# One input queue, redealt PSUM banks and interleaved cross attention in a two-layer decoder step on eight cores

## What was changed

The inputs `mem`, `xk`, `prm`, `con`, `xw` and `rope_t` are no longer loaded through ScalarE's queue but through SyncE's, between the weight units. Four memory units instead of three precede `rk`. PSUM banks are dealt anew in the memory units, the wide products and the keys. In cross attention the first half's scores are issued ahead of the sample's query; each half's probabilities are made and turned before the next step of the sample; the first three fills get a bank each.

```diff
-MEM_FIRST = 3
+MEM_FIRST = 4
+        def wide_bank(t):
+            return t if t < len(WIDE["rk"][0]) else (t - len(WIDE["rk"][0])) % WIDE_BANKS
+        key_banks = (3, 0, 5, 2)
+        def value_bank(l, half):
+            return 4 if l == 0 and half == 0 else 6
         def bank_of_memory(l, c):
-            return 3 if l and c in CROSS_MEM else 6 + c % 2
+            if l:
+                return (3, 0, 1)[c] if c in CROSS_MEM else 6 + c % 2
+            return 4 + (c + 2) % 4 if c < MEM_FIRST else 6 + c % 2
...
             for n in range(len(STREAM)):                       # SyncE
+                if n < 2:
+                    load(memr[:, 4 * n:4 * n + 4, :], a["mem"][:, 4 * n:4 * n + 4, :], f"ld_m{n}")
+                elif n == 2:
+                    load(prm[:, :], a["par"], "ld_prm")
+                    x_load(0)
+                elif n == 4:
+                    x_load(1)
+                elif n == 5:
+                    x_load(2)
+                elif n == 6:
+                    x_load(3)
+                    load(con[:, :], a["con"], "ld_con")
+                elif n == 7:
+                    load(xw[:, :, :], a["xw"], "ld_xw")
+                    load(rope_t[:, :, :, :], a["rope_t"], "ld_rt")
                 if BEFORE[n] is not None:
                     slot_free(*STREAM[BEFORE[n]])
...
                     if l and c in CROSS_MEM:                   # TensorE, memory_unit
-                        pe.wait_ge(ss("mk_ev"), KC + c)
-                    elif c >= 2:
+                        pe.wait_ge(ss("mk_ev"), KC)
+                        pe.wait_ge(ss("xs_k"), MT)
+                    elif l or c >= MEM_FIRST:
                         pe.wait_ge(ss("mk_ev"), KC * l + c - 1)
...
-                        if half == 0:
+                        if half == 0 and l == 0:
+                            pe.wait_ge(ss("wide_ev"), len(WIDE["rk"][0]))
+                        elif half == 0 or l == 0:
                             pe.wait_ge(ss("mk_ev"), KC * l + KC)
...
-                            if kk == 0 and t >= WIDE_BANKS:     # token_major
+                            if kk == 0 and t in (4, 5):
+                                pe.wait_ge(ss("mk_ev"), MEM_FIRST)
+                            if kk == 0 and t > 6 + WIDE_BANKS - 1:
                                 pe.wait_ge(ss("wide_ev"), t - WIDE_BANKS + 1)
                             elif kk == 0 and t == 6:
+                                pe.wait_ge(ss("wide_ev"), len(WIDE["rk"][0]))
+                            elif kk == 0 and t == 10:
                                 pe.wait_ge(ss("mv_ev"), 2)
...
-            pe.wait_ge(ss("wide_ev"), len(TARGETS))             # keys
             for h in range(H):
                 if h >= 2:
                     pe.wait_ge(ss("sk_ev"), h - 1)
+                elif h == 0:
+                    pe.wait_ge(ss("wide_ev"), TARGET["sv", 4] + 1)
+                else:
+                    pe.wait_ge(ss("wide_ev"), len(TARGETS))
...
-            pe.wait_ge(ss("sk_ev"), H)
+            pe.wait_ge(ss("sk_ev"), 2)
             query_tile(0)
...
+                scores(0)                                      # TensorE, cross
                 pe.wait_ge(ss("xs_q"), l + 1)
                 for c in range(KC):
                     ins = mm(ps[:, c // 4, (c % 4) * P:(c % 4 + 1) * P], qxl[:, c, :], ident, start=True, stop=True)
                 ins.then_inc(ss("xs_qb"), 1)
-                scores of both halves, then the turn of cst, then fill(0, 2), then the turns of both halves
+                scores(1)
+                turned(0)
+                if l == 0:
+                    fill(0, 1)
+                pe.wait_ge(ss("xs_z"), l + 1)
+                for m in range(MT):
+                    ins = pe.transpose(ps[0:H, 2, m * P:(m + 1) * P], cst[:, m * H:(m + 1) * H], ident)
+                ins.then_inc(ss("xs_t"), 1)
+                if l == 0:
+                    fill(1, 1)
+                turned(1)
...
             for c in range(KC):                                # ScalarE
                 square_x(c)
                 high_x(c)
                 if c % 2 == 0:
                     hi("rk", c // 2)
-                elif c // 2 < MEM_FIRST:
-                    memory_out(0, c // 2)
-                if c == 1:
-                    load(xw[:, :, :], a["xw"], "ld_xw")
-                    load(rope_t[:, :, :, :], a["rope_t"], "ld_rt")
+                elif c // 2 < 2:
+                    memory_out(0, c - 1)
+                    memory_out(0, c)
...
-                    if l == 0 and t:                           # ScalarE, cross
-                        hi("mem1", 2)
...
                 if l == 0:
                     memory_out(1, 0)
+                    hi("mem1", 2)
                     memory_out(1, 1)
-                    hi("mem1", 3)
...
+                largest(0)                                     # VectorE, cross
                 dve.wait_ge(ss("xs_qb"), l + 1)
                 dve.wait_ge(ss("ld_cm"), 32 * (l + 1))
                 for m in range(MT):
                     tt(cmk[:, m, :]..., ps[:, 0:2, :], ALU.mult, ss("xs_k"))
-                largest(0), the sum of cmk into cst, largest(1)
+                probabilities(0)
+                largest(1)
+                dve.wait_ge(ss("xs_k"), MT * (l + 1))
+                dve.tensor_reduce(cst[:, 0:MT * H], ..., AXX, ALU.add).then_inc(ss("xs_z"), 1)
+                probabilities(1)
                 dve.wait_ge(ss("xs_t"), 2 * l + 1)
                 dve.tensor_reduce(cst[0:H, 16:17], ps[0:H, 2, 0:MEM], AXX, ALU.max, negate=True)
-                probabilities(0), probabilities(1)
```

More of the change, by code:

```diff
@@ L419, in slot_free, with load, x_load @@
                     sp.wait_ge(tile_done, TILE[name, c] + 1)
+            def load(dst, src, name):
+                sp.dma_start(dst, src).then_inc(ss(name), 16)
+            def x_load(i):
+                load(xk[:, 2 * i:2 * i + 2, :], a["xk"][:, 2 * i:2 * i + 2, :], f"ld_x{i}")
             for n in range(len(STREAM)):
+                if n < 2:
[13 more added lines that the diff above has]
+                    load(rope_t[:, :, :, :], a["rope_t"], "ld_rt")
                 if BEFORE[n] is not None:
@@ L599, in memory_unit @@
                             for m in range(MT):
-                                ins = mm(ps[:, 6 + m, :], x[:, 2 * kk + k2, m * P:(m + 1) * P],
+                                ins = mm(ps[:, value_bank(l, half) + m, :], x[:, 2 * kk + k2, m * P:(m + 1) * P],
                                          w[:, k2 * 512:(k2 + 1) * 512], start=kk == 0 and k2 == 0 and n == 0,
@@ L623, in token_major @@
                                 for n, (x, w) in enumerate(((xh, w_h), (xl, w_h), (xh, w_l))):
-                                    ins = mm(ps[:, t % WIDE_BANKS, :], x[:, k, tok(c):tok(c) + P],
+                                    ins = mm(ps[:, wide_bank(t), :], x[:, k, tok(c):tok(c) + P],
                                              w[:, k2 * 512:(k2 + 1) * 512], start=k == 0 and n == 0,
@@ L701, in _ @@
                         for g in range(3):
-                            ins = mm(ps[:, 3 * (h % 2) + g, 0:XG], w[:, k * P:(k + 1) * P],
+                            ins = mm(ps[:, key_banks[h] + g, 0:XG], w[:, k * P:(k + 1) * P],
                                      x[:, k, g * XG:(g + 1) * XG], start=k == 0 and n == 0,
@@ L922, in cross, with scores @@
                     product(f"wq{l}", c, rhs, width, ready if c == 0 else None)
[L925 to L932, removed]
+                def scores(t):
                     for h in range(H):
@@ L940, in cross, with turned @@
                     ins.then_inc(ss("x_s"), 1)
[L942 to L948, removed]
+                def turned(t):
                     pe.wait_ge(ss("x_p"), 2 * l + t + 1)
@@ L955, in cross @@
                     ins.then_inc(ss("x_tr"), 1)
+                if l == 1:
+                    pe.wait_ge(ss("mv_ev"), 4)
+                scores(0)
+                pe.wait_ge(ss("xs_q"), l + 1)
+                for c in range(KC):
+                    ins = mm(ps[:, c // 4, (c % 4) * P:(c % 4 + 1) * P], qxl[:, c, :], ident, start=True, stop=True)
+                ins.then_inc(ss("xs_qb"), 1)
+                scores(1)
[9 more added lines that the diff above has]
+                turned(1)
                 pe.wait_ge(ss("xs_p"), l + 1)
@@ L979, in cross @@
                 pe.wait_ge(ss("x_oev"), 4 * (l + 1))
+                if l == 0:
+                    pe.wait_ge(ss("mk_ev"), KC + len(CROSS_MEM))
                 for c in range(KC):
@@ L1069, in step @@
                 act.wait_ge(ss("act_step"), steps[0])
[L1071 to L1080, removed]
             def table(name):
@@ L1110, in memory_out @@
                     half = (c - KC) // 4
-                    fn(mv[:, :, half * 512:(half + 1) * 512], ps[:, 6:8, :], ACT.Copy, ss("mv_ev"))
+                    b = value_bank(l, half)
```

(22 more changed lines are left out.)

## The computation

```python
# layer 0: hp = rmsnorm(xp, g_mix[0])
rq, rk, rv, rg, sq, sk, sv = split(hp @ w_in)    # retention and stick-breaking attention
# each layer l: the memory's keys and values (outputs too), then cross attention
mk = mem_prompt @ xa_wk[l]
mv = mem_prompt @ xa_wv[l]
q = (rmsnorm(xp, g_cross[l]) @ xa_wq[l])
p = softmax(einsum('bthd,bmhd->bhtm', q, mk) * HD_X ** -0.5)
xp = xp + einsum('bhtm,bmhd->bthd', p, mv) @ xa_wo[l]
# the sample xs likewise, against cache_mem_k[l] and cache_mem_v[l]; then a gated FFN per layer
```

## Baseline

| | before |
|---|---|
| time, median of 3 runs | 912.6 us (910.69 to 913.79) |
| the profiled execution's own time | 907.57 us |
| its span, slowest core | 905.8 us (cores 896.8 to 905.8) |
| TensorE busy | 850.1 us, 94% |
| VectorE, ScalarE, GpSimd busy | 41%, 30%, 18% |
| chain that ended last | PE 83%, DMA 9%, DVE 3%, ACT 2% |
| memory traffic in the first two slices of 22.6 us | 269 and 295 GB/s |
| `xk`, four loads of 1,026 KB, issue to landing | 24.8 us median |
| granted TensorE clock, mean of the span | 0.976 |

### Profiler output for the unedited kernel

One profiled execution on the slowest core, in us unless ns is written; L12 is line 12 of the kernel. 1 busy time (PEld: TensorE's weight loads), 2 busy tenths in 40 slices (PEclk: granted clock), 3 DMA queues, 4 the chain that ended last, 5 costly groups with the idle time before them and its releaser, 6 DMA issues.

```text
span 905.8 us, 13540 instructions; the slowest of 8 cores (896.8 to 905.8 us)
## 1 busy us (share of the span) xinstructions
PE 850.1 (94%) x5654; PEld 793.3 (88%) x5654; DVE 370.5 (41%) x777; ACT 272.7 (30%) x588; POOL 165.7 (18%) x106
## 2 busy tenths in 40 slices
PE   4899899999999999898999999999989979899995
PEld 3779688889987889887999999999988959899995
DVE  1949970000135753227144432027992252434301
ACT  4826412121022532214133332012234231343400
POOL 3536803132012231022001103003414000000000
PEclk9999999999999997999999999999998999999998
DMA  9823431115074448982668888875667895799962
GB/s 269 295 80 109 135 93 58 37 48 169 1 198 116 150 101 227 309 236 72 157 192 249 251 249 244 237 200 165 202 198 173 229 297 146 220 289 289 298 207 25
DMA packets 44013, 163.54 MB, mean 181 GB/s; under 512 B 5136, under 2 KB 6192, under 8 KB 42160
## 3 DMA queue, kind: packets, MB, share of 16 engines
q1 hardware_dynamic: 38496, 136.87, 52.0%
q0 software_dynamic: 4016, 18.37, 7.3%
q10 hardware_dynamic: 1440, 7.43, 2.5%
HBM read 156.43 MB, written 6.22 MB: 180 GB/s over the span
## 4 chain that ended last, share of the span: by engine, by line
PE 83%; DMA 9%; DVE 3%; ACT 2%; issue 1%; ACTq 0%; POOL 0%; SPq 0%; DVEq 0%; POOLq 0%
PE ps L660 34%; PE ps L624 14%; PE ps L998 10%; PE ps L702 5%; PE ps L586 5%; PE ps L600 5%; DMA pgk<-in_ck,pt 4%; DMA prm<-in_par 2%; DMA raw<-in_wts 2%; DMA raw_wh<-in_wts 1%; PE ps L885 1%; PE ps L937 1%; PE ps L969 1%; PE ps L875 1%; PE ps L748 1%
## 5 line engine op out<-in xcount | busy, mean ns | idle before, releaser
L660 PE MATMUL ps<-Hn,raw_wl 128*128 128x164 f32 (+1 forms) x880 | 118.4, 294 | 2.7 <-DVE Hn L1453 2.2
L660 PEld LDWEIGHTS ps<-Hn,raw_wl 128*128 128x128 f32 x880 | 115.7, 190 | 4.3 <-issue 3.4
L660 PE MATMUL ps<-Hn,raw 128*128 128x164 f32 (+1 forms) x848 | 113.1, 293 | 0.0
L660 PEld LDWEIGHTS ps<-Hn,raw 128*128 128x128 f32 x848 | 110.8, 190 | 0.3 <-issue 0.2
L1453 DVE SCALAR_TENSOR_TENSOR frow<-U,prm,frow 128x164 f32<-128x164 f32 (+1 forms) x176 | 59.8, 381 | 110.2 <-ACT frow L1059 110.2
L443 POOL TENSOR_TENSOR wl<-raw,wh 128x1024 fp32r<-128x1024 f32 x32 | 81.6, 2558 | 124.9 <-ACT wh L1059 124.7
L624 PE MATMUL ps<-wh,xh 128*128 128x512 f32 x176 | 70.2, 399 | 1.2 <-ACT mv L1059 1.2
L624 PE MATMUL ps<-wh,xl 128*128 128x512 f32 x176 | 69.6, 395 | 0.0
L624 PE MATMUL ps<-wl,xh 128*128 128x512 f32 x176 | 69.2, 393 | 0.0
L1450 DVE TENSOR_TENSOR X<-ps,X 128x164 f32<-128x164 f32 (+1 forms) x40 | 12.6, 316 | 130.4 <-PE ps L998 79.5
L1059 ACT ACTIVATE U<-ps 128x164 f32<-128x164 f32 (+1 forms) x88 | 25.9, 294 | 111.0 <-PE ps L660 111.0
(11 more groups left out here) (271 smaller groups left out, 1399.7 us busy)
## 6 DMA issues: line engine op xcount, KB each, us to landing
raw<-in_wts SPq DMA_DIRECT2D x140, 512.0 KB, 5.4
raw_wl<-in_wts SPq DMA_DIRECT2D x92, 512.0 KB, 5.6
raw_wh<-in_wts SPq DMA_DIRECT2D x28, 512.0 KB, 5.9
xk<-in_xk ACTq DMA_DIRECT2D x4, 1026.0 KB, 24.8
out_mk<-mkT POOLq DMA_DIRECT2D x2, 1024.0 KB, 11.0
out_mv<-mv POOLq DMA_DIRECT2D x2, 1024.0 KB, 12.4
cmk<-in_cmk POOLq DMA_DIRECT2D x2, 1024.0 KB, 6.4
cmv<-in_cmv POOLq DMA_DIRECT2D x2, 1024.0 KB, 9.4
```

The costliest lines, as they stand in the source:

```text
L660: ins = mm(ps[:, bank(t), 0:n], w[:, k * P:(k + 1) * P], rhs(k), start=k == 0, stop=k == KC - 1)
```

## On the chip

The kernel now needs 0.59% less time.

| | before | after |
|---|---|---|
| time, median of 5 runs each | 911.48 us (910.25 to 913.79) | 903.74 us (902.50 to 908.81) |
| ratio, with its 95% interval | | 0.9941 (0.9919 to 0.9964) |
| the profiled execution's own time | 907.57 us | 908.81 us |
| its span, slowest core | 905.8 us | 906.8 us |

The change made the kernel faster: 0.59% by the ratio, 5.4 us of 911.48, with an interval of 3.3 to 7.4 us. All ratios here are of fast runs, in which neither die was slower at a lower mean clock. The two medians lie 7.7 us apart, a little beyond that interval; the text goes by the ratio and says where the difference matters. The profiled execution of after is the slowest of its five, so its span tells nothing of the gain; its stages do. These lines are from the page of after: its span, the engines' busy times, what the DMA moved in 40 slices, and the chain that ended last by engine.

What follows compares the result with a forecast made beforehand. The prediction took TensorE to bound the kernel, busy 94% of the span, so only its gaps could be won. It summed 4.5 + 3.8 + 3 = 11.3 us, leaving 901.3 us, and predicted 902 us, likely within 895 to 909.5.

Steps and rivals of the forecast that it cites:

- three terms: Whole kernel: start 4.5 us, banks 3.8 us and cross attention net 3 us, together 11.3 us saved.
- The start: Ahead of `rk`: first product near 7 us, `rk` at 27 us, one memory unit already done; 4.5 us saved.
- The banks: Memory's values through the keys: new banks take away TensorE's waits for `mv`, `V` and at the keys; 3.8 us saved.
- four waits: Values and keys: two waits for `mv` of 1.2 us each, `V` 0.8 us, the keys about 0.6 us.
- Cross attention: Both layers: `qxl` waits covered, layer 0's `mkT` waits gone, layer 1's output product about 1 us later; net 3 us saved.
- All waits that were forecast to go: Cross attention: both waits for `qxl`, 2.4 us together, and in layer 0 the other 3.4 us of `mkT` waits.
- The way to a slower time that was named: Each quarter of `rk`: TensorE waits for late x and weights, some 15 us in all, ending near 916 us; slower: 0.06.

## Looking back

### Why the prediction was right in the time and off in its terms

The change made the kernel 5.4 us faster by the ratio (interval 3.3 to 7.4 us). **The main cause is the new dealing of the PSUM banks from the memory units behind `rk` to the first query tile.** With only those banks and the fourth memory unit put into the old kernel, the first query tile started at 245.9 us instead of 252.3 us, and the time was 0.9955 of before (0.9937 to 0.9973), 4.1 us less. The two were not run apart; the stretches tell them apart, as the unit won nothing up to the units behind `rk`. The prediction forecast 11.3 us as the sum of three terms. The direction and the time held (902 us forecast, 903.74 us measured); the gain was about half of the forecast one, and each term had another size. That the time came so near is in part luck: one term fell away, one was halved, and one came out larger.

*The start, forecast 4.5 us saved: this step failed.* The prediction said that the first product would come near 7 us, that `rk` would start at 27 us instead of 29.6, and that a memory unit of 2.9 us would then be already done (2.6 and 2.9 us, of which it took off 1 us without saying for what). The first product came at 8.6 us (10.3 before, median of the cores), and `rk` started at 31.7 us instead of 29.5. With the memory unit credited, the way to the units behind `rk` became 1.0 us longer. Two things were left out of the sum.

- The fourth memory unit took a buffer from `rk`. The weights go through a ring of four buffers, so `rk`'s first weight, now the fifth unit, could be issued only when the first unit had been split, at 10.6 us instead of 2.1, and landed at 26.0 us instead of 20.0. ScalarE splits it between the first and the second slice of x and waited for it, so the second slice was ready at 31.8 us (27.7 before). TensorE idled 4.8 us. In that chain VectorE's sum of squares ran beside GpSimd's split of the weight and took 2.54 us instead of 1.21; before it took 2.69 us, but nothing on TensorE waited for it.
- Idle time costs the clock. The granted clock was 0.57 from 32 to 37 us, near 1.2 GHz, and `rk` as a whole took 41.3 us where it took 39.5. With the banks and the fourth unit alone, one core idled only 2.9 us ahead of `rk`: its clock stayed at 1.00 and the first 72 products took 17.0 us, where the other seven cores fell to between 0.52 and 0.72 and took 18.2 to 19.1 us. The length of the idle time alone does not decide: with the old loads, on another chip, one core fell to 0.62 after 2.3 us.

The prediction did see that the sum of bytes is the same; it then credited the order of loading all the same. The first two slices moved 258 and 303 GB/s, and 269 and 295 before. The Trainium skill says in "DMA: Bandwidth & Descriptors", section "Issuing engines are not separate DMA queues", that transfers started by different engines run on the same DMA engines. The trace agrees in that one queue moved as much as two. With the old loads put back, the first query tile came at 246.6 us, and with the single queue, on the same chip, at 246.8 and 247.0 us: the single queue gains nothing. And in the kernels with the old loads and four memory units `rk` too started later than before (30.2 to 30.5 us) and took 41.3 to 41.6 us: the unit moved into the idle time ahead of `rk` was paid for by a later `rk`.

*The banks, forecast 3.8 us: right in kind, too small; they gave 6.2 us.* The units behind `rk` became 3.6 us shorter beyond the moved unit, `rv` to `sk` 1.0 us, `sk` to the first query tile 1.6 us. The forecast counted four waits. It missed a wait of 0.6 us for a key tile ahead of the values, which goes too, and it put 0.6 us on the last keys where 1.37 us stood: that wait was filed under "issue", though the query tile started right behind the end of VectorE's copy of the keys.

*Cross attention, forecast 3 us net, of which 4 us in layer 0 and a loss of 1 us in layer 1: it gave 1.5 us.* Layer 0's stretch fell from 55.2 to 53.7 us, and with layer 1 put back into the old order it was 53.7 us too, while it stayed 55.2 us with the banks alone. All waits that were forecast to go went. But with the third fill earlier, TensorE waited 2.0 us for GpSimd's split of it and 0.9 us for the high part. The split started 0.45 us into VectorE's product over the sample's cached values and took 4.04 us instead of 2.35: it ended 2.2 us behind the end of that product. VectorE's next sum started inside the split, took 3.25 us instead of 1.22, and ended 1.1 us behind the split. The Trainium skill says in "SBUF — State Buffer", section "SBUF: two separate sides", that VectorE, in an instruction with two inputs in SBUF, and GpSimd take a shared port pair as an exclusive lock, so that the one that starts second waits for the whole instruction of the other. The trace agrees, in both kernels: before, the split was first, and VectorE's product took 4.11 us instead of 2.29, for which TensorE did not wait. In layer 1 the output product started 16.6 us behind the last query product in both kernels, where 1 us later was forecast; the table load came 0.8 us later, where over 2 us was forecast. With layer 1 alone in the old order the kernel took 0.9939 of before (0.9918 to 0.9960): the order of layer 1 makes no difference that was measured.

*The sum again.* 1.0 us lost, 6.2 and 1.5 us won make 6.7 us; 5.4 us (3.3 to 7.4) were measured, and 7.7 us by the medians, so that no rest is certain. If there is one, two places can hold it. The stretch from layer 1's last query product to its FFN takes about 43 or about 45 us, according to whether the clock falls a second time, and it did on two of eight cores before and on five of eight after. It did so in the old order as well, with the banks alone, so the interleaving is not the cause. And between the first query tile and layer 0's cross attention TensorE waited 2.0 to 3.7 us for `lg`, which ScalarE makes for the products with `V`, on all eight cores of after, and of the kernels with the banks alone and with layer 1 in the old order, but on only four of eight before: a part of what the banks won may have been waited away there. Whether these two differences come from the change or are chance, one profiled execution of each kernel does not settle; it is left open.

The way to a slower time that was named, x and the weights of `rk` coming late through the single queue, was real in part: there were 4.8 us of idle time once, not 15 us over four quarters, and with the old loads 3.7 us of it stayed.

### What to carry to other kernels

Follow a wait for a buffer to the copy that frees it, and count the waits filed under "issue" too: one more bank here and there gave more than everything else in this change, since each such wait stood alone on the path. The order of loading won nothing here, as the same bytes landed at the same rate. Before one more unit goes ahead in a ring of buffers, ask which unit loses its buffer, which in-order engine stands behind that one, and what the idle time does to the clock. When work is moved earlier, look for what it now runs beside, and which of the two starts first.

### What the runs showed of the hardware

- TensorE's granted clock was at or near half, 0.50 to 0.66, in the first 5 us of `rk` after idle times of 4.7 to 5.5 us on all eight cores of after, and at 0.88 or more in the 5 us behind; the price was 2.1 us on `rk`'s first 72 products (18.95 us against 16.83).
- Behind sixteen products of two columns each and a gap of 0.3 us the clock fell a second time on some cores and not on others of the same execution. That fall cost 1.7 us (16.3 us against 14.7 for the 128 products behind it); with the later return from the first fall the stretch was about 2.5 us longer.
- GpSimd's split and VectorE's products and sums with two inputs hold each other up, and the one that starts second pays: the split took 4.04 us against 2.35 when VectorE was first, VectorE's product 4.11 us against 2.29 when the split was first.
